# Down products of the ConvFFN: a row tile's two column halves issued together, by stationary operand

## The diff under test

`pe_down` now treats the two column halves of a row tile together. It waits once per row tile, for the condition that the second half had. The six matmuls go high by high for both halves, high by low for both, low by high for both, so that a stationary operand is followed by all that uses it: four matmuls on `hi`, then two on `lo`. A sample tile has four on `hi`. `dn_mm` is still raised once a half, by that half's last matmul. `pe_last` is not touched.

```
             for t in range(NT):
+                q = 2 * t + 1
+                pe.wait_ge(dn_ev, V * 18 + max(q + 1, min(q + DC - 1, DC)))
+                out = [ps[:, DN_BANK[(2 * t + c) % 4], :] for c in range(2)]
+                dh, dl = ([d[:, c * 512:(c + 1) * 512] for c in range(2)] for d in (d_hi, d_lo))
+                hi = g_hi[:, par, SEQ:NTOK + NS] if t == NPT else g_hi[:, par, tok_cols(t)]
                 for c in range(2):
-                    q = 2 * t + c
-                    pe.wait_ge(dn_ev, V * 18 + max(q + 1, min(q + DC - 1, DC)))
-                    d = d_hi[:, c * 512:(c + 1) * 512], d_lo[:, c * 512:(c + 1) * 512]
-                    if t == NPT:
-                        last = mm2(pe, ps[:, DN_BANK[q % 4], :], g_hi[:, par, SEQ:NTOK + NS], *d, True, True)
-                    else:
-                        last = mm3(pe, ps[:, DN_BANK[q % 4], :], g_hi[:, par, tok_cols(t)], g_lo[:, par, tok_cols(t)], *d, True, True)
-                    last.then_inc(dn_mm, 1)
+                    pe.matmul(out[c], hi, dh[c], start=True, stop=False)
+                if t == NPT:
+                    for c in range(2):
+                        pe.matmul(out[c], hi, dl[c], start=False, stop=True).then_inc(dn_mm, 1)
+                else:
+                    for c in range(2):
+                        pe.matmul(out[c], hi, dl[c], start=False, stop=False)
+                    lo = g_lo[:, par, tok_cols(t)]
+                    for c in range(2):
+                        pe.matmul(out[c], lo, dh[c], start=False, stop=True).then_inc(dn_mm, 1)
```

## The computation

```
def conv_ffn(x, gain, w_up, cw, cb, w_down, past_rows):
    T = x.shape[1]
    up = rms_norm(x, gain) @ w_up
    ext = jnp.concatenate([past_rows, up], axis=1)
    conv = cb + sum(cw[j] * ext[:, j:j + T] for j in range(CONV_W))
    out = (jax.nn.silu(conv[..., :D_FF]) * conv[..., D_FF:]) @ w_down
    return out, ext[:, ext.shape[1] - (CONV_W - 1):]

# D_MODEL = 1024, D_FF = 2816, two layers; afterwards xp = xp + fp and xs = xs + fs
```

## The kernel as it stood

| what | value |
|---|---|
| median of three runs (lowest, highest) | 2944.59 us (2937.91, 2946.65) |
| the profiled execution, its span | 2939.4 us |
| mean granted TensorE clock | 0.988 of full speed |
| TensorE busy with matmuls | 2839.9 us, 97% |
| TensorE busy with weight loads (overlaps) | 2588.7 us, 88% |
| VectorE busy | 1753.7 us, 60% |
| ScalarE busy | 1108.2 us, 38% |
| chain that ended last, TensorE's share | 91% |
| line 2106, adds on VectorE | 640 of 688 ns each |
| idle time before these adds, ended by TensorE | 246.4 us, 40 times |
| matmuls on d by lines 361, 362 and 363 | 672 each, 390 ns each |

### One profiled run, no edit

How to read it: one execution, slowest core, us unless ns; L and a number is a source line. 1 busy time by engine, 2 the same in 40 slices (tenths; PEclk the granted TensorE clock), 3 DMA queues, 4 the chain that set the end, 5 groups by cost and what they waited for, 6 DMA issues and landing times.

```text
span 2939.4 us, 55654 instructions
## 1 busy us (share of the span) xinstructions
PE 2839.9 (97%) x22376; PEld 2588.7 (88%) x22376; DVE 1753.7 (60%) x2686; ACT 1108.2 (38%) x2058; POOL 89.9 (3%) x154
## 2 busy tenths in 40 slices
PE   6999999999999999999998999999999999999999
PEld 6998899999999999888996666667999999999998
DVE  4324345777777777733115777774257777777776
ACT  5362243222223222525225777773242222223322
POOL 0000000000000000000010000000000000000000
PEclk9999999999999999999999999999999999999999
DMA  4121211111111111222457777765111111111112
GB/s 150 50 67 65 88 30 37 45 51 53 43 43 43 43 43 43 103 72 82 136 157 238 238 238 244 249 225 201 40 36 43 43 43 43 43 43 43 48 45 74
DMA packets 190181, 265.92 MB, mean 90 GB/s; under 512 B 9704, under 2 KB 138238, under 8 KB 190028
## 3 DMA queue, kind: packets, MB, share of 16 engines
q1 hardware_dynamic: 164464, 197.75, 20.7%
q0 software_dynamic: 16224, 57.26, 6.0%
q10 hardware_dynamic: 9340, 8.66, 1.0%
HBM read 235.95 MB, written 27.68 MB: 90 GB/s over the span
## 4 chain that ended last, share of the span: by engine, by line
PE 91%; ACT 4%; DVE 2%; issue 1%; DMA 1%; SPq 0%; ACTq 0%; POOL 0%; DVEq 0%
PE ps L361 24%; PE ps L363 24%; PE ps L362 24%; PE ps L486 2%; PE ps L1340 2%; PE ps L1348 2%; PE ps L1268 2%; PE ps L1280 2%; PE ps L1366 2%; PE ps L1312 2%; PE ps L370 1%; PE ps L371 1%; ACT k_t L1422 1%; PE ps L1645 1%; ACT bp_s L1461 1%
## 5 line engine op out<-in xcount | busy, mean ns | idle before, releaser
L361 PE MATMUL ps<-ff_hi,w_hi 128*128 128x352 f32 (+1 forms) x2112 | 691.7, 327 | 1.6 <-DVE ff_lo L523 1.6
L363 PE MATMUL ps<-ff_hi,w_lo 128*128 128x352 f32 (+1 forms) x2112 | 690.7, 327 | 0.0
L362 PE MATMUL ps<-ff_lo,w_hi 128*128 128x352 f32 (+1 forms) x2112 | 690.4, 327 | 0.0
L2106 DVE TENSOR_TENSOR x<-x,ps 128x512 f32<-128x512 f32 x640 | 436.2, 688 | 246.6 <-PE ps L363 246.4
L361 PE MATMUL ps<-w_hi,act_hi 128*128 128x256 f32 x1600 | 460.0, 288 | 6.2 <-ACT v_all L723 1.7
L363 PE MATMUL ps<-w_hi,act_lo 128*128 128x256 f32 x1600 | 453.1, 283 | 0.0
L362 PE MATMUL ps<-w_lo,act_hi 128*128 128x256 f32 x1600 | 452.9, 283 | 0.0
L361 PEld LDWEIGHTS ps<-ff_hi,w_hi 128*128 128x128 f32 x2112 | 398.3, 189 | 3.5 <-DVE ff_lo L523 1.9
L362 PEld LDWEIGHTS ps<-ff_lo,w_hi 128*128 128x128 f32 x2112 | 399.0, 189 | 1.6
L363 PEld LDWEIGHTS ps<-ff_hi,w_lo 128*128 128x128 f32 x2112 | 397.9, 188 | 0.0
L361 PEld LDWEIGHTS ps<-w_hi,act_hi 128*128 128x128 f32 x1600 | 304.5, 190 | 16.9 <-issue 10.1
(11 more groups left out here) (339 smaller groups left out, 3982.8 us busy)
## 6 DMA issues: line engine op xcount, KB each, us to landing
pk_raw<-in_cache_sb_k_dram SPq DMA_DIRECT2D x128, 384.0 KB, 3.6
w_raw<-in_w_up_dram SPq DMA_DIRECT2D x88, 512.0 KB, 5.0
d_raw<-in_w_down_dram POOLq DMA_DIRECT2D x44, 512.0 KB, 3.5
pv_hi<-in_cache_sb_v_dram SPq DMA_DIRECT2D x32, 384.0 KB, 4.1
pv_lo<-in_cache_sb_v_dram SPq DMA_DIRECT2D x32, 384.0 KB, 4.2
pv_raw<-in_cache_sb_v_dram SPq DMA_DIRECT2D x32, 384.0 KB, 4.3
pv_own<-in_cache_sb_v_dram SPq DMA_DIRECT2D x32, 384.0 KB, 4.5
w_raw<-in_w_in_b_dram SPq DMA_DIRECT2D x20, 512.0 KB, 4.8
```

The source lines that it names most:

```text
L361: pe.matmul(out, ahi, bhi, start=first, stop=False, **kw)
L362: pe.matmul(out, ahi, blo, start=False, stop=False, **kw)
L363: return pe.matmul(out, alo, bhi, start=False, stop=last, **kw)
L2106: dve.tensor_tensor(xs, xs, ps[:, DN_BANK[(2 * t + c) % 4], :], ALU.add).then_inc(dn_ev, 1)
```

## Expected

The prediction took TensorE, busy 97% of the span, to bound the kernel. Nothing from the order itself and 18 us of delay from later bank release, on 2944 us, gave 2962 us, range 2944 to 2984.

## On the chip

Run time stayed within half a per cent, up by 0.32%.

The changed kernel takes 2949.28 us (median of 20 runs), the kernel before 2938.27 us in as many runs beside it: slower by 11.0 us, a ratio of 1.0032 with a 95% interval from 1.0023 to 1.0042.

The account below looks back on a forecast made before the run.

Parts of the forecast that it names:

- Nothing from the new order itself: Down stage: each matmul keeps its own load and repeated-operand steps are no shorter, so the order alone changes nothing.
- The release of the banks as the cost: PSUM banks in the down stage: first add starts at 1.35 us, second ends at 2.64, delaying the tile after next.
- The size: Down stage: 0.06 to 0.26 us delay, 160 times, 10 to 42 us in all; 0.11 us each taken, 18 us.
- the one from the end of the add to the next matmul: Down-stage handover: load 0.12 us after the add's end, matmul 0.03 to 0.23 us later, delay 0.06 to 0.26 us.
- The count of tiles: Down stage: the delay falls on row tiles 2, 4, 6 and 8 of each of 40 units, 160 times.
- The base: Whole kernel: the unchanged time of 2944 us, on which the forecast of 2962 us stood.
- The strongest way to the other side: Down stage: quick VectorE-to-TensorE handover or earlier adds, no tile waits, time stays 2944 us; chance of within 0.3%: 0.31.

## Afterwards

### Why the prediction was right in its mechanism and wrong in its size

**The main cause, shown.** The changed order finishes the first half of a row tile with the fifth of six matmuls, so the two adds queue on VectorE, and the second ends 2.64 us after the tile's start. The single wait asks for both banks before the tile after next, whose weight load would begin 2.54 us after that start. In the third tile (tile 2, counted from 0) the load comes at 2.69, 0.15 us late; in seven of nine row tiles of each of 40 units it waits for the adds, 0.12 to 0.15 us behind its place, and the down stage, the 52 matmuls of a unit, takes 12.10 us in place of 11.83. That is 0.27 us, and 10.8 us in 40 units, beside the 11.0 us by which the kernel got slower. It takes both parts: with the single wait in the old order the stage was 11.83 us and the kernel took 2936.8 us; with the new order and a wait for each half 11.83 us and 2940.9. The kernel before took 2939.2 us beside them, in a stage of 11.83. Halving the adds, or ending the first half with the fourth matmul, also brought 11.83 us.

**Nothing from the new order itself: right.** A weight load stood before every matmul, also before one whose stationary operand was just in use, and those steps were no shorter. After the change there are as many loads, 22376, and in the two row tiles without a wait the steps are the same to 1 ns. The Trainium skill, page "TensorE: Matmul & The Clock Gate", section "Step-by-step: what each phase is for", says that loading apart from computing lets one load serve several matmuls. No run here shows that: each matmul had a load of its own in either order, 0.19 us long and, where nothing was waited for, within the 0.227 us of the matmul ahead of it. With the new order and a wait for each half the kernel took 2940.9 us against 2939.2, no clear difference.

**The release of the banks as the cost: right.** The forecast put the first add at 1.35 us and the end of the second at 2.64; the trace shows 1.35 and 2.64.

**The size: wrong.** The forecast was a delay of 0.11 us on every second row tile, four of each unit, 0.44 us a unit and 18 us in all; the down stage grew by 0.27 us, and the kernel by 11.0. The step that failed is the one from the end of the add to the next matmul, which gave the 0.11. It allowed 0.12 us until the load, taken from a single wait elsewhere in the trace, and 0.03 to 0.23 us from there to the matmul, and counted as loss what went beyond 2.73 us. Measured are 0.05 and 0.07 us: 2.64 + 0.05 + 0.07 = 2.76. The 2.73 came from the mean step; but the first nine steps of a stage are mostly longer (224 to 236 ns) than the later 227 ns, and the kernel before starts that tile at 2.76 as well. So the first matmul of tile 2 is not late at all. The late load holds up the load behind it, which began 0.11 us after it, and the loss shows as a first step of 267 ns in place of 227. The count of tiles failed too: tile 3, for which the forecast counted no wait, still had its load 0.12 us late, and the wait fell on all seven later tiles. With the slower steps behind the wait that is some 39 ns a tile (0.27 us / 7), more tiles at a smaller price each. One error makes the forecast too high and the other too low, so the total is nearer than either by luck.

**The base.** The forecast of 2962 us stood on a median of 2944.59 us from three runs; over twenty runs the kernel before takes 2938.27. That is 6.3 us of the 12.7 between 2962 and 2949.28; the rest is the size.

**The strongest way to the other side**, that the adds or the handover leave enough time and nothing changes, did not come about, but by little: the load was late by 0.12 to 0.15 us, and ending the first half one matmul (0.23 us) earlier removed all of it.

### What to carry to other kernels

When two accumulations are interleaved, look at when each of them ends and not only at the sum of the work: here they ended one matmul apart, their consumers queued, and four banks no longer covered the path from product through add to bank. Count that path against the start of the next weight load, not of the next matmul, and wait for each buffer where it is first used. Before reordering for the sake of the stationary operand, see in the trace whether a load disappears, or whether a step with a repeated operand is any shorter; here neither was so.

### What the runs showed of the hardware

- A matmul need not wait for the recorded end of its weight load. In the changed kernel tile 2's load ran from 2.69 to 2.88 us after the stage's start and its matmul began at 2.76. The Trainium skill, page "TensorE: Matmul & The Clock Gate", section "Architectural detail: the array is 16× 32×32, not 1× 128×128", says that "MATMUL can begin before LDWEIGHTS completes"; the trace agrees, with 0.117 us of overlap by the recorded times.
- A load that came 0.15 us late left its own matmul in time and cost 0.04 us at the next one: the load behind it began 0.108 us after it, where loads in steady running begin 0.227 us apart. In most tiles the next steps took up to 9 ns more than 227. What in TensorE makes these later steps longer was not tried; with the wait gone they were 227 ns again.
- Queued adds follow each other at 0.60 us though each is recorded with 0.68, so a pair holds VectorE for 1.29 us and not 1.37.
